# Top-k rounds of the index search placed in other attention steps, and new orders of requests and sums at the head and tail of the expert stage

### Which function is being tuned?

```python
# mixer B: index search, then attention over the chosen keys
idx_score = sum_i w[c, i] * relu(q_idx[c, i] @ k_idx.T)      # 4 index heads
idx_score = where(key_pos < end_of_chunk, idx_score, -inf)
sel = top_k(idx_score, 128)
s = q @ k[sel].T * 64**-0.5 - slope * abs(q_pos - sel)       # 8 heads of 64
o_b = softmax(s) @ v[sel]
# mixer A: HGRN2 gated recurrence -> o_a (4 heads, 128x128 state)
h = layer_norm(ALPHA * x + concat(o_a, o_b) @ w_out)
# channel mixer
gates = top 8 of 64 experts, from the 4 best of 8 groups, weights normalised, * 2.5
ffn = sum_e gates[:, e] * ((silu(h @ wg[e]) * (h @ wu[e])) @ wd[e])   # each expert 256 wide
ffn += (silu(h @ ws_gate) * (h @ ws_up)) @ ws_down                    # shared expert
out = layer_norm(ALPHA * h + ffn)
```

### Which lines change?

- Attention: the last 7 rounds of the search for tile 3 ran one per step in steps 0 to 6, with `equal_to_least` in step 7 and `mask` in step 8. Now step 0 has one, steps 1 and 8 have three each, and `equal_to_least` and `mask` stand in step 9. `residual` moves ahead of the step's scores, and the rounds stand behind the step's `normed` and `mixer_a`.
- Head of the expert stage: the four `shared_y` sums stand between the first index computations instead of behind them; `rows_t(0)` on PE waits for three of them, the first body for all four; `value_load` of the loop count moves behind the first body on PE, ACT, DVE and POOL. The gate and down matrices of the fifth slot's first expert (two thirds of its bytes) are requested once the router has chosen; the up matrix still waits for `meta_v`.
- Tail: the rows k = 4 and k = 5, loaded and awaited singly, become pairs; for tile 2 DVE adds 4 and 5 and PE 6 and 7, for tile 3 PE adds 4 to 7 (before, DVE added 4 and PE 5 to 7 for both).

```diff
-        ROW_AT = {(0, 4): 4096, (1, 4): 4096 + 1024, (2, 4): 38144 + 2048, (3, 4): 0,
-                  (0, 5): 6144 + 4096, (1, 5): 6144 + 5120, (2, 5): 12288, (3, 5): 12288 + 1024}
+                   (0, 4): 4096, (1, 4): 10240, (2, 4): 12288, (3, 4): 18432 + 2048,
+                   (0, 6): 12288 + 2048, (1, 6): 12288 + 4096, (2, 6): 18432, (3, 6): 31360}
...
@@ SP: weights of the first experts
+            sp.wait_ge(S["ro_sel"], 1)
+            load_gate(expert(0, 7), 4)
+            load_down(expert(0, 7), 4)
+
             sp.wait_ge(S["sh_y"], 2 * AHEAD)
             sp.dma_start(ln2_g, ln2_g_in[0:1, :].broadcast_to([P, DM])).then_inc(S["ld_ln2"], 16)
             sp.dma_start(ln2_b, ln2_b_in[0:1, :].broadcast_to([P, DM])).then_inc(S["ld_ln2"], 16)
             sp.wait_ge(S["meta_v"], 1)
-            load_gate_up(expert(0, 7), 4)
-            load_down(expert(0, 7), 4)
+            load_up(expert(0, 7), 4)
...
@@ SP: rows of the tail
             sp.wait_ge(Y_ST[0], stored)
-            load_rows(2, 4)
-            sp.wait_ge(S["early_v"], 3)
-            load_rows(3, 4)
-            sp.wait_ge(S["dn_m"], 4 * i_end + 16)
+            sp.wait_ge(Y_ST[1], stored)
+            sp.wait_ge(S["dn_m"], 4 * i_end + 20)
             load_rows(0, 4)
             load_rows(1, 4)
 
-            sp.wait_ge(S["dn_m"], 4 * i_end + 20)
-            sp.wait_ge(Y_ST[1], stored)
-            load_rows(0, 5)
-            load_rows(1, 5)
             sp.wait_ge(S["gu_m"], 4 * i_end + 24)
-            load_rows(2, 5)
-            load_rows(3, 5)
-
             sp.wait_ge(S["dn_m"], 4 * i_end + 24)
             sp.wait_ge(Y_ST[2], stored)
-            for t in range(NT):
+            load_rows(0, 6)
+            load_rows(1, 6)
+            for t in (2, 3):
+                load_rows(t, 4)
                 load_rows(t, 6)
...
@@ DVE: attention steps
+            TOP_AT = {0: (9, 10), 1: (10, 13), 8: (13, 16)}
             for g in range(PAIRS + 1):
+                if g in RES_STEP:
+                    residual(*RES_STEP[g])
                 if g < PAIRS:
                     scores(2 * g)
                     scores(2 * g + 1)
-                last_round = TOPK // 8 - TOP_AHEAD
-                if g < last_round:
-                    top_rounds(3, TOP_AHEAD + g, TOP_AHEAD + g + 1)
-                if g == last_round:
-                    equal_to_least(3)
-                if g == last_round + 1:
-                    mask(3)
                 if g:
                     normed(2 * g - 2)
                     normed(2 * g - 1)
                 if g in MIXER_STEP:
                     mixer_a(MIXER_STEP[g])
-                if g in RES_STEP:
-                    t, half = RES_STEP[g]
-                    residual(t, half)
-                    if half:
-                        row_stats(t)
+                if g in TOP_AT:
+                    top_rounds(3, *TOP_AT[g])
+                if g == 9:
+                    equal_to_least(3)
+                    mask(3)
+                if g in RES_STEP and RES_STEP[g][1]:
+                    row_stats(RES_STEP[g][0])
...
@@ DVE: head of the expert stage
             first_indices(0)
+            dve.wait_ge(S["st_h"], 16 * NT)
+            shared_y(0, 0)
...
             first_indices(1)
+            shared_y(0, 1)
+            positions(1)
+            positions(2)
             first_indices(2)
+            shared_y(1, 0)
...
-            dve.wait_ge(S["st_h"], 16 * NT)
-            shared_y(0)
-            shared_y(1)
-            for c in range(1, MAXC):
+            shared_y(1, 1)
+            for c in range(3, MAXC):
                 ins = positions(c)
...
@@ DVE: tail
             add_rows(0, 4)
+            late_h(3)
             add_rows(1, 4)
-            add_rows(0, 5)
-            late_h(3)
-            add_rows(1, 5)
             add_rows(0, 6)
             less_mean(0)
             centred(0)
-            add_rows(2, 4)
+            add_rows(1, 6)
             finished(0)
-            add_rows(1, 6)
             less_mean(1)
             centred(1)
-            add_rows(3, 4)
+            add_rows(2, 4)
             finished(1)
...
@@ PE: head of the expert stage
             shared_down(1, 1)
+            pe.wait_ge(S["sh_y"], 2 * AHEAD - 1)
+            rows_t(0, 0, 0, True)
+            pe.wait_ge(S["sh_y"], 2 * AHEAD)
+            body(0, 0, 0, BODY, first=True)
             pe.wait_ge(S["nch_ready"], 1)
             n_mid = pe.value_load(n_int[0:1, 0:1], min_val=BODIES - 2, max_val=BODIES * MAXC - 2)
             n_end = pe.snap(n_mid + 1)
-            pe.wait_ge(S["sh_y"], 2 * AHEAD)
-            rows_t(0, 0, 0, True)
-            body(0, 0, 0, BODY, first=True)
...
@@ PE: tail
+            late_pairs(2, (6,))
+            late_pairs(3, (4, 6))
```

More of the change, by code:

```diff
@@ L151, in hybrid_block @@
                    (2, 0): 28672, (2, 2): 38144, (3, 0): 6144, (3, 2): 6144 + 2048,
-                   (0, 6): 12288 + 2048, (1, 6): 12288 + 4096, (2, 6): 18432, (3, 6): 18432 + 2048}
-        ROW_AT = {(0, 4): 4096, (1, 4): 4096 + 1024, (2, 4): 38144 + 2048, (3, 4): 0,
-                  (0, 5): 6144 + 4096, (1, 5): 6144 + 5120, (2, 5): 12288, (3, 5): 12288 + 1024}
[2 rows of a table added]
         z_at = [at(start, DM) for start in (28672, 6144 + 2048, 28672, 6144)]
@@ L159, in hybrid_block @@
         y_in = {key: at(start, 2, DM) for key, start in PAIR_AT.items()}
-        y_in |= {key: at(start, 1, DM) for key, start in ROW_AT.items()}
         ident = sb("ident", [P, P])
@@ L222, in hybrid_block @@
             xt_e gu_m si_a h_v ht_m dn_m y_a y_v fin_v tail_m mean2_v sq2_a rs2_v fin_h out_st""".split()
-        names += [f"y_ld{t}{k}" for t in range(NT) for k in (0, 2, 4, 5, 6)]
+        names += [f"y_ld{t}{k}" for t in range(NT) for k in (0, 2, 4, 6)]
         S = {n: sem(n) for n in names}
@@ L432, in expert, with load_gate, load_up @@
                 return b + s * BODIES
+            def load_gate(e, s):
+                sp.dma_start(w_gu[s][:, 0], gate_w[bass.ds(e, 1)].rearrange("e (p k) f -> (e p) k f", k=KD)).then_inc(W_GU[s], 16)
             def load_gate_up(e, s):
-                sp.dma_start(w_gu[s][:, 0], gate_w[bass.ds(e, 1)].rearrange("e (p k) f -> (e p) k f", k=KD)).then_inc(W_GU[s], 16)
+                load_gate(e, s)
+                load_up(e, s)
+            def load_up(e, s):
                 sp.dma_start(w_gu[s][:, 1], up_w[bass.ds(e, 1)].rearrange("e (p k) f -> (e p) k f", k=KD)).then_inc(W_GU[s], 16)
@@ L484, in load_rows @@
             def load_rows(t, k):
-                rows = 2 if (t, k) in PAIR_AT else 1
-                sp.dma_start(y_in[t, k], y_v8[t][:, k:k + rows]).then_inc(S[f"y_ld{t}{k}"], 16)
+                sp.dma_start(y_in[t, k], y_v8[t][:, k:k + 2]).then_inc(S[f"y_ld{t}{k}"], 16)
             def early_rows(i0, n):
@@ L677, in _ @@
                 first_gather(i)
+            body(0, first=True)
             pool.wait_ge(S["nch_ready"], 1)
@@ L680, in _ @@
             n_end = pool.snap(n_mid + 1)
-            body(0, first=True)
             with pool.Fori(1, n_end) as n:
@@ L869, in _ @@
                 shared_t(t)
-            act.wait_ge(S["nch_ready"], 1)
-            n_mid = act.value_load(n_int[0:1, 0:1], min_val=BODIES - 2, max_val=BODIES * MAXC - 2)
-            n_end = act.snap(n_mid + 1)
             def rows_t(i, r, early=False):
@@ L915, in _ @@
             body(0, 0, first=True)
+            act.wait_ge(S["nch_ready"], 1)
+            n_mid = act.value_load(n_int[0:1, 0:1], min_val=BODIES - 2, max_val=BODIES * MAXC - 2)
+            n_end = act.snap(n_mid + 1)
             with act.Fori(1, n_end) as n:
@@ L1183, in shared_h, with shared_y @@
                 v.tensor_tensor(h_e[:, t], silu_g[:, t], bank(f"sg{t}")[:, DE:2 * DE], ALU.mult).then_inc(S["sh_h"], 1)
[L1185 to L1190, removed]
+            def shared_y(t, half):
+                dve.wait_ge(S["units"], made(f"sd{t}{half}"))
+                av = acc[:, t, half * 512:(half + 1) * 512]
+                v.scalar_tensor_tensor(av, av, ALPHA, bank(f"sd{t}{half}"), ALU.mult, ALU.add).then_inc(S["sh_y"], 1)
             def per_tile(r, n=NE):
@@ L1362, in add_rows @@
                 o = y_in[2, 0][:, 0] if (t, k) in ((2, 0), (2, 2)) else acc[:, t]
-                for j in range(2 if (t, k) in PAIR_AT else 1):
+                for j in range(2):
                     if (t, k, j) == (2, 0, 0):
@@ L1920, in late_down, with late_pairs @@
                           ws_dn_2[:, k, half * 512:(half + 1) * 512], start=k == 0, stop=False)
-                for k, j in ((5, 0), (6, 0), (6, 1)):
+            def late_pairs(t, pairs):
+                for k in pairs:
                     pe.wait_ge(S[f"y_ld{t}{k}"], 16)
-                    for half in range(2):
-                        last = m(ps[:, TAIL_BANKS[t][half], :], ident[:], y_in[t, k][:, j, half * 512:(half + 1) * 512],
-                                 start=False, stop=j == 1)
+                    for j in range(2):
```

(3 more changed lines are left out.)

### What did one profiled run look like?

One profiled execution on the slowest core, in us unless ns is written; L12 is line 12 of the kernel. 1 busy time (PEld: TensorE's weight loads), 2 busy tenths in 40 slices (PEclk: granted clock), 3 DMA queues, 4 the chain that ended last, 5 costly groups with the idle time before them and its releaser, 6 DMA issues.

```text
span 977.8 us, 17385 instructions
## 1 busy us (share of the span) xinstructions
PE 941.8 (96%) x6758; PEld 421.8 (43%) x6758; DVE 371.0 (38%) x951; ACT 235.1 (24%) x470; POOL 135.0 (14%) x155
## 2 busy tenths in 40 slices
PE   6999999988999989999999999999999999999996
PEld 4444478764445643333333333333333333333342
DVE  1056897376453683122222222222222222221488
ACT  1234712363331302111111111222111111112123
POOL 3000141110000021111111111111111111111000
PEclk9999999998999999999999999999999999999999
DMA  9014123025100869999999999999999999999993
GB/s 300 6 43 173 43 86 130 1 87 223 47 1 1 335 224 348 376 410 400 409 419 410 403 420 411 415 418 409 422 412 414 420 401 416 422 412 413 423 412 150
DMA packets 60810, 285.15 MB, mean 292 GB/s; under 512 B 9921, under 2 KB 20417, under 8 KB 33889
## 3 DMA queue, kind: packets, MB, share of 16 engines
q1 hardware_dynamic: 46656, 250.90, 63.7%
q0 software_dynamic: 14112, 33.68, 9.0%
HBM read 271.96 MB, written 29.36 MB: 308 GB/s over the span
## 4 chain that ended last, share of the span: by engine, by line
PE 83%; DVE 13%; issue 1%; DMA 1%; ACT 1%; SPq 0%; DVEq 0%; ACTq 0%
PE ps L1827 35%; PE ps L1850 17%; PE ps L1678 6%; PE ps L1812 5%; PE ps L1511 5%; PE ps L1596 4%; DVE arena L1031 2%; DVE top L1029 2%; DVE arena L1373 2%; PE ps L1727 1%; DMA arena<-in_w_in 1%; PE ps L1658 1%; PE ps L1648 1%; PE ps L1668 1%; PE ps L1521 1%
## 5 line engine op out<-in xcount | busy, mean ns | idle before, releaser
L1827 PE MATMUL ps<-arena 128*32 128x512 f32 x3072 | 341.5, 596 | 1.1 <-ACT arena L693 1.1
L693 ACT ACTIVATE arena<-ps 128x512 f32<-128x512 f32 (+5 forms) x260 | 139.4, 575 | 287.4 <-PE ps L1850 147.5
L1827 PEld LDWEIGHTS ps<-arena 128*32 128x32 f32 x3072 | 95.3, 110 | 204.5 <-issue 201.6
L1850 PE MATMUL ps<-arena 128*32 128x512 f32 x1536 | 173.6, 592 | 0.0
L1320 DVE SCALAR_TENSOR_TENSOR arena<-ps,slot_v,arena 128x256 f32<-128x256 f32 x48 | 23.2, 484 | 284.2 <-ACT arena L892 284.2
L664 POOL DMA_INDIRECT y_rows<-arena,idx_s x48 | 49.1, 1022 | 445.8 <-DVE arena L1327 445.8
L1850 PEld LDWEIGHTS ps<-arena 128*32 128x32 f32 x1536 | 49.8, 110 | 113.7 <-issue 113.6
L892 ACT ACTIVATE arena<-ps 128x256 f32<-128x256 f32 x48 | 18.4, 384 | 297.8 <-PE ps L1827 297.8
L1511 PE MATMUL ps<-arena 128*128 128x512 f32 x176 | 78.7, 605 | 2.5 <-DMA arena<-in_w_in 2.5
L1327 DVE COPY arena<-ps 128x512 f32<-128x512 f32 x48 | 33.2, 692 | 121.7 <-PE ps L1850 121.7
L1812 PEld LDWEIGHTS ps<-ident,arena 128*128 128x128 f32 x384 | 46.6, 194 | 42.4 <-issue 38.9
(11 more groups left out here) (268 smaller groups left out, 730.6 us busy)
## 6 DMA issues: line engine op xcount, KB each, us to landing
arena<-in_w_e_gate SPq DMA_DIRECT2D x64, 1024.0 KB, 9.8
arena<-in_w_e_up SPq DMA_DIRECT2D x64, 1024.0 KB, 12.8
arena<-in_w_e_down SPq DMA_DIRECT2D x64, 1024.0 KB, 13.3
arena<-y_rows SPq DMA_DIRECT2D x12, 1024.0 KB, 13.5
arena<-in_w_in SPq DMA_DIRECT2D x8, 1024.0 KB, 5.1
arena<-in_w_out SPq DMA_DIRECT2D x2, 2048.0 KB, 9.4
arena<-y_rows SPq DMA_DIRECT2D x8, 512.0 KB, 8.0
arena<-in_x SPq DMA_DIRECT2D x4, 512.0 KB, 5.5
```

What stands on the lines that cost most here:

```text
L693: return a.activation(o, i, ACT.Copy)
L1827: last = m(ps[c * QUAD:(c + 1) * QUAD, 2 + i2(r), :], xgT[:, i2(r), k * P + c * QUAD:k * P + (c + 1) * QUAD], w[:, :, k], start=k == 0, st ...
L1850: last = m(ps[c * QUAD:(c + 1) * QUAD, 5 + half, :], heT_x[:, i2(r), k * P + c * QUAD:k * P + (c + 1) * QUAD], w[:, k, half * 512:(half + ...
```

### How fast was the old version?

| quantity | value |
|---|---|
| median of three runs (lowest to highest) | 980.63 us (977.49 to 981.94) |
| time of the profiled execution | 979.53 us |
| its span | 977.8 us |
| PE busy | 941.8 us (96%) |
| DVE busy | 371.0 us (38%) |
| chain that ended last, by engine | PE 83%, DVE 13%, issue 1%, DMA 1%, ACT 1% |
| PE busy in 210 to 230 us (attention, tile 1) | 14.06 of 20 us, clock 0.82 |
| DVE busy in the same stretch | 18.95 of 20 us |
| PE busy in 320 to 900 us (experts) | 573.93 of 580 us, clock 1.00, DMA share 0.99 |
| DVE busy in 950 to 978 us (tail) | 24.03 of 28 us |

### What did the forecast say?

PE was taken to set the time, busy 96% of the span, with gains only in its waits outside the expert loop and the clock lost around them: 4.5 + 1.5 + 1.8 - 0.5 + 0.7 = 8.0 us, so 972.6 us, 8 in 10 between 968 and 979.

### What happened to the run time?

Run time went down by 1.3%.

The changed kernel took 966.36 us (median of four, 964.39 to 969.21) beside 979.69 us for the kernel before in the same series: 13.3 us less, ratio 0.987 with a 95% interval of 0.9848 to 0.9892. Its profiled execution has a span of 965.6 us against 977.8.

What follows compares the result with a forecast made beforehand.

Steps and rivals of the forecast that it cites:

- the clock: First projection half behind tile 1's attention: 9.07 us against 7.06 for the next; with less PE standing, 1.5 of 2.0 us back.
- the waits for the bank: Attention of tile 1: PE waits 2.3 us for projection banks not yet emptied; residual ahead of the scores frees its bank sooner.
- Attention, standing: Attention of tile 1: of PE's 4.7 us wait for probabilities and 2.3 us for banks, 4.5 of 7.0 us back.
- The feared case: Steps 8 and 9: search rounds and closing outlast the projections, PE stands about 4 us at each, clock falls, about 984 us.
- Head, standing: Head of the experts: PE waits 2.6 us for shared_y; three sums under shared products, the fourth under first transposes: 1.8 us back.
- reading the loop count between the bodies: Head of the experts: the loop count, once read during the shared_y wait, is now read between bodies: 0.5 us lost.
- the earlier weights end no wait on PE: Head of the experts: requesting the fifth slot's weights earlier ends no wait on PE; no gain was counted.
- Tail: Tail, set by DVE: its short stand for ACT's square root, 1.28 us on the chain, is better filled: 0.7 us back.

### Why was the prediction wrong?

The forecast was 972.6 us with 968 as the lowest; the kernel took 966.36 us. The direction was right, the gain of 13.3 us was forecast as 8.0.

**The main cause of the outcome.** PE stands less in three places outside the expert loop, and runs at a fuller clock around two of them for certain; each place gives about 4 us. The places are the attention steps up to the second projection half, the steps from there to the first projection half of tile 2, and the head of the expert stage. With the search rounds moved alone the kernel took 975.44 us, with the residual put ahead of the scores alone 974.19 us, with the new head of the expert stage alone 974.71 us, beside 979.09 us for the kernel before; the tail alone changed nothing (ratio 0.9999, 0.9983 to 1.0015). By their ratios the three single gains are 4.2, 4.0 and 4.1 us, 12.3 us together, so the parts add up to most of the whole. In the means of four traces to each order (three with the new head) the three stretches get 4.1, 4.0 and 4.0 us shorter. Of these 12.1 us, 5.6 are standing (2.7, 1.1, 1.8) and 6.5 are PE's busy time for the same matmuls (1.4, 2.9, 2.2).

**The step that failed: the clock.** The prediction counted 1.5 us of clock at one place, the first projection half behind the search rounds, and nothing at the other two. Measured were 2.9 and 2.2 us at the two places that it put at nothing.

It had the waits for the bank, 2.3 us, but not the slow matmuls behind them. In each of the four traces with the old order of the residual, one of the two waits of 1.1 us (the second in the kernel before, the first in the other three) was followed by matmuls at a granted clock of 0.50; with the residual ahead of the scores the clock stayed at 1.00 in all four. So a move that ended 2.3 us of waits was worth 4.0 us.

At the head of the experts the chain of the kernel before showed the loss: the first gate-up (64 matmuls of an expert's gate and up matrices) took 8.77 us there and a later one 7.00. In all four traces with the old head it took 8.54 to 9.89 us, in all four with the new order of `shared_y` 7.07 or 7.08 us.

At the one place that was counted, the size agreed by luck. PE's busy time up to the second projection half fell by 1.4 us in the mean of four traces with either search order, but the ranges overlap (40.58 to 43.11 us and 39.41 to 41.15), and matmuls at a clock of 0.50 stand there in all eight. The first projection half took 9.07 us in the trace before alone; three others with the old search order show 7.06, 7.07 and 7.71 us. How much clock the search rounds cost is not shown.

**Attention, standing.** Forecast 4.5 us of 7.0; measured 3.8 us (2.7 and 1.1). The reading was right that the search rounds made PE stand: with them moved alone PE stood 3.15 us from attention step 0 to the second projection half, where it stood 6.2 before. The stand did not go away whole, since PE now waits 2.4 us in one piece for ScalarE, where the kernel before showed 1.1 us. The feared case, search rounds in step 8 and the closing in step 9 outlasting the projection halves (984 us), did not come: PE is busy 10.00 and 9.88 us of the two 10 us windows from 230 to 250 us.

**Head, standing.** Forecast 1.8 us, measured 1.8 us, but not by the way forecast: the wait of 2.6 us for the shared sums went whole, and a wait of 0.6 to 1.1 us for the first gather of tokens, which the forecast did not count, came in its place. The agreement is luck in part. The 0.5 us charged for reading the loop count between the bodies is not seen: from the first gate-up's end to the last down matmuls' end the kernel took 563.90 us before and 563.78 after. That the earlier weights end no wait on PE was right: with them requested late again and the rest of the change kept, the kernel took 966.94 us. In that trace PE did not wait for the gather at all.

**Tail.** Forecast 0.7 us back; the tail's stretch grew by 0.9 us (42.91 to 43.78). The forecast read 1.28 us of ScalarE's work on the chain as VectorE's stand, which was 0.4 us, so 0.7 us could not come back there. The 0.4 us went, but the forecast overlooked that `late_h(3)`, now behind two of the late row sums where it stood behind three, waits 1.2 us for ScalarE's silu. With it behind four sums the stretch grew by another 1.6 us in the one trace; the time, 968.69 us, is not told apart from 966.36.

By its terms the forecast was 4.5 + 1.5 + 1.8 - 0.5 + 0.7 = 8.0 us. The profiles give 3.8 + 1.8 of standing, 6.5 of clock (5.1 of it at the two places put at nothing) and -0.9 of tail, 11.2 us; the interval of the measured ratio, 0.9848 to 0.9892, is 10.6 to 14.9 us.

### What carries over to other kernels?

Where TensorE waits, compare the matmuls behind each wait with the same matmuls elsewhere in the chain (8.77 against 7.00 us here), and count that difference into the price of the wait; at two of the three places here the clock was worth more than the standing (2.9 and 2.2 us against 1.1 and 1.8). Order work on the evacuating engine by who waits for it: the sum that frees a bank or starts the next stage first, searches and statistics behind it. In one profile such clock losses come and go, so read their size from several profiles that share the code in question.

### What did the runs show of the hardware?

A clock loss can follow a short wait. In the kernel before, PE stood 2.6 us and, after 1.17 us of transposes, 1.1 us ahead of the first gate-up; its first 17 matmuls then took 4.03 us in the chain, 237 ns each, where a gate-up at full clock takes 7.00 us for 64, 109 ns each. The granted clock was 0.50 from 363.5 to 365.5 us, the lower of the two levels, 1.2 against 2.4 GHz; the 0.93 of the whole stretch there is a mean over both.

Not every such wait is followed by a loss. After the change PE still stood 1.1 and 1.2 us at the same place, and the clock stayed at 1.00. Of two waits of 1.1 us for a bank only one was followed by a loss in each of four traces, and not always the same one. In the tail PE stood 0.8 us ahead of the last shared down matmuls and they took 7.03 us; with `late_h(3)` moved back it stood 2.1 us and they took 8.73. What decides between these cases is not shown.

The Trainium skill, page "TensorE: Matmul & The Clock Gate", section "Part 1: The HAM clock gate", says that the throttled state is the default and that activity releases it; these rows agree in that the clock fell behind standing and was back at 1.00 while PE worked on.

Executions of the same code also differ ahead of the change: attention step 0 began between 191.0 and 195.7 us in eight profiles, with a mean clock of 0.96 to 1.00 in the first 80 us. Why one execution starts at a lower clock stays open.
